# Three weight remainders of the differential attention's loop, taken by VectorE instead of GpSimd

## What was changed

POOL's `split` goes with its three calls. On DVE, iterations 5 to 8 of the loop each end with half a remainder, 128x1024 (columns 0 to 1023 of block n1+2 in iteration 5 and the other half in 6; the same for n1+3 in 7 and 8); the second half counts `lo_ready`. Behind the loop DVE takes the whole remainder of n1+4 with its own `split`, where it waited for POOL's.

```diff
@@ pool
-            def split(n):
-
-                pool.wait_ge(lo_ready, RING + n)
-                pool.wait_ge(hi_ready, n + 1)
-                pool.tensor_tensor(w_lo[:, n % RING, :], raw[:, n % RING, :], w_hi[:, n % RING, :].bitcast(F32),
-                                   ALU.subtract).then_inc(lo_ready, 1)
-
...
                 for h in range(3, DA_H):
                     head_norm(h)
-                    if h in (3, 5, 7):
-                        split(first["da_out"] + (h - 3) // 2 + 2)
@@ vector, da()
+                def split_part(n, part):
+                    dve.wait_ge(hi_ready, n + 1)
+                    at = slice(part * D, part * D + D)
+                    ins = dve.tensor_tensor(w_lo[:, n % RING, at], raw[:, n % RING, at], w_hi[:, n % RING, at].bitcast(F32),
+                                            ALU.subtract)
+                    if part:
+                        ins.then_inc(lo_ready, 1)
+
                 for i in range(4, DA_H + 3):
                     if i <= DA_H:
                         mix_maps(i - 1)
...
                     if i <= DA_H + 1:
                         head_normed(i - 2)
-                dve.wait_ge(lo_ready, RING + n1 + 5)
+                    if 5 <= i <= DA_H:
+                        split_part(n1 + 2 + (i - 5) // 2, (i - 5) % 2)
+                split(n1 + 4)
```

## The program it belongs to

```python
def _diff_attention(xn, w_in, q_gain, k_gain, lam, subln, w_out, lam_init):
    q, k, v = jnp.split(xn @ w_in, 3, axis=-1)
    q = _rms(q.reshape(B, T, H, 2, Dh), q_gain) * (Dh ** -0.5)
    k = _rms(k.reshape(B, T, H, 2, Dh), k_gain)
    ...
        s = jnp.einsum('bhmqd,bhmkd->bhmqk', qb, k)
        p = jax.nn.softmax(s + bias[None, :, None], axis=-1)
        a = p[:, :, 0] - lmbda * p[:, :, 1]
        return jnp.einsum('bhqk,bhkd->bhqd', a.astype(v.dtype), v)
    ...
    o = _rms(o, subln) * (1.0 - lam_init)
    return o.reshape(B, T, H * 2 * Dh).astype(xn.dtype) @ w_out
```

## The kernel as it stood

| | |
|---|---|
| median of 3 runs | 1442.01 us (1441.88 to 1442.16) |
| the profiled execution | 1445.4 us, its span 1443.6 us |
| granted TensorE clock, mean | 0.998 |
| HBM read | 251.13 MB |
| busy: PE, DVE, ACT, POOL | 98%, 63%, 50%, 9% of the span |
| DVE's remainders (L1265) | 226, 517.8 us |
| POOL's remainders (L1110) | 3, 13.8 us |

### Profiler output for the unedited kernel

One profiled execution on the slowest core, in us unless ns is written; L12 is line 12 of the kernel. 1 busy time (PEld: TensorE's weight loads), 2 busy tenths in 40 slices (PEclk: granted clock), 3 DMA queues, 4 the chain that ended last, 5 costly groups with the idle time before them and its releaser, 6 DMA issues.

```text
span 1443.6 us, 21403 instructions
## 1 busy us (share of the span) xinstructions
PE 1421.3 (98%) x7935; PEld 1199.9 (83%) x7935; DVE 904.3 (63%) x1073; ACT 722.3 (50%) x921; POOL 129.1 (9%) x111
## 2 busy tenths in 40 slices
PE   8999999999999999999999999999999989999999
PEld 7888888768888888888888778888888778888887
DVE  5666666767666676566644455666665776576564
ACT  5454555656444554444544444544445755354442
POOL 0000022441000010000100110000000152010000
PEclk9999999999999999999999999999999999999999
DMA  8665665325555556566654544665666312155552
GB/s 262 204 197 179 209 223 186 132 89 185 194 187 191 189 177 199 183 198 195 233 185 146 176 145 161 214 193 177 200 211 219 121 58 90 59 196 185 194 188 85
DMA packets 157627, 253.03 MB, mean 175 GB/s; under 512 B 9808, under 2 KB 101504, under 8 KB 157312
## 3 DMA queue, kind: packets, MB, share of 16 engines
q1 hardware_dynamic: 154736, 247.21, 52.4%
q10 hardware_dynamic: 2832, 5.01, 1.0%
HBM read 251.13 MB, written 1.05 MB: 175 GB/s over the span
## 4 chain that ended last, share of the span: by engine, by line
PE 91%; DVE 4%; ACT 2%; issue 1%; DMA 1%; SPq 0%; POOL 0%; DVEq 0%; ACTq 0%
PE bank L1948 26%; PE bank L1877 15%; PE bank L1878 15%; PE bank L1879 15%; PE bank L1952 14%; DVE w_lo L1265 1%; PE bank L1889 1%; PE bank L2331 1%; ACT w_hi L582 1%; DMA x<-in_x 1%; ACT room L759 1%; PE bank L2263 0%; DVE recip_lam L1458 0%; PE bank L1998 0%; DVE kT L1640 0%
## 5 line engine op out<-in xcount | busy, mean ns | idle before, releaser
L1265 DVE TENSOR_TENSOR w_lo<-raw,w_hi 128x2048 fp32r<-128x2048 f32 x226 | 517.8, 2292 | 343.1 <-ACT w_hi L582 342.5
L582 ACT ACTIVATE w_hi<-raw 128x2048 fp32r<-128x2048 f32 x229 | 437.3, 1910 | 224.1 <-PE bank L1952 143.3
L1948 PE MATMUL bank<-xT,w_hi 128*128 128x512 f32 (+1 forms) x1680 | 450.7, 390 | 0.0
L1948 PEld LDWEIGHTS bank<-xT,w_hi 128*128 128x128 f32 x1680 | 287.8, 189 | 40.3 <-DVE xT L1365 0.3
L1952 PEld LDWEIGHTS bank<-xT,w_lo 128*128 128x128 f32 x1680 | 248.5, 189 | 29.3
L1952 PE MATMUL bank<-xT,w_lo 128*128 128x256 f32 (+1 forms) x1680 | 257.7, 280 | 0.0
L1877 PE MATMUL bank<-w_hi,xT 128*128 128x512 f32 x508 | 204.2, 402 | 0.2 <-DVE xT L1837 0.2
L1879 PE MATMUL bank<-w_hi,xT 128*128 128x512 f32 x508 | 198.4, 391 | 0.0
L1878 PE MATMUL bank<-w_lo,xT 128*128 128x512 f32 x508 | 197.9, 390 | 0.0
L1879 PE MATMUL bank<-w_hi,hT_lo 128*128 128x512 f32 x500 | 194.6, 389 | 0.0
L1877 PE MATMUL bank<-w_hi,hT_hi 128*128 128x512 f32 x496 | 193.9, 391 | 0.0
(11 more groups left out here) (314 smaller groups left out, 1070.3 us busy)
## 6 DMA issues: line engine op xcount, KB each, us to landing
raw<-in_ffn_w_in SPq DMA_DIRECT2D x174, 512.0 KB, 4.7
raw<-in_ffn_w_out SPq DMA_DIRECT2D x88, 512.0 KB, 4.1
raw<-in_w_ff SPq DMA_DIRECT2D x64, 512.0 KB, 4.2
raw<-in_rt_w_in SPq DMA_DIRECT2D x48, 512.0 KB, 4.6
raw<-in_w_in SPq DMA_DIRECT2D x28, 512.0 KB, 4.8
raw<-in_da_w_in SPq DMA_DIRECT2D x24, 512.0 KB, 4.8
raw<-in_rt_w_out SPq DMA_DIRECT2D x16, 512.0 KB, 4.3
raw<-in_da_w_out SPq DMA_DIRECT2D x8, 512.0 KB, 4.0
```

Of the source, the lines that this page charges most:

```text
L582: act.activation(w_hi[:, n % RING, :], raw[:, n % RING, :], ACT.Copy).then_inc(hi_ready, 1)
L1265: dve.tensor_tensor(w_lo[:, n % RING, :], raw[:, n % RING, :], w_hi[:, n % RING, :].bitcast(F32), ALU.subtract).then_inc(lo_ready, 1)
L1948: return pe.matmul(out, hi[:, k, cols], mov, start=j == 0 and k == 0 and not tok, stop=j == 1 and k == 3)
```

## Expected

PE was taken as the bound, busy 98% of the span, so DVE and POOL count only where PE waits. Gains of 0.91 and 1.78, all else 0, took 2.69 from the median 1442.01: 1439.3 us, range 1438.5 to 1440.5.

## On the chip

About level: a run takes 0.2% less time than it did.

The changed kernel took 1439.78 us (median of 20 runs, 1438.95 to 1442.19), the kernel before 1442.07 us (20 runs, 1441.69 to 1446.80): ratio 0.998, 95% interval 0.9974 to 0.9985. The gain is small and real: 2.29 us by the medians, 2.74 us by the lowest times.

The account below looks back on a forecast made before the run.

Parts of the forecast that it names:

- The first hold: Iteration 6: DVE's small L1458, held 1.76 us by POOL's remainder, is freed; only 0.91 us comes back.
- The second hold: Iteration 8: L1458 held 1.77 us by POOL's remainder; freeing it brings head 7's turn on PE another 1.78 us earlier.
- The halves and the whole remainder: Remainders added to DVE in iterations 5 to 8 and behind the loop stand in its waits: cost 0.
- The bound of 0.09: Most that the half ahead of iteration 8 could delay the last mixing, in us; the forecast took 0.
- POOL's norms beside the mixing: Rival: norms of heads 4 and 6 hold DVE's mixing in iterations 6 and 8; gain 1.53, 1440.5 us; chance 0.05.
- The whole holds: Rival: both holds, iterations 6 and 8, come back whole; gain 3.53, time 1438.5 us; chance 0.10.
- DVE as the bound: Rival: halves and whole remainder lie on the path, in and behind the loop; 3.98 slower, 1446.0 us; chance 0.05.
- nothing at the end: Rival: the loop's shift is lost in some later wait, time 1442.0 us; chance 0.04.
- its 3.4 us above the median: The profiled execution of the kernel before was 3.4 us above the median, claimed as a whole and not in the loop.

Follow-up runs that it names:

- e1: The kernel before with only block n1+2's remainder moved to DVE, as two halves in iterations 5 and 6; 1440.99 us, ratio 0.9991 to the kernel before.
- e5: The changed kernel with one more half remainder on DVE in iteration 5; 1440.13 us, ratio 0.9986 to the kernel before.
- e2: The kernel before with only block n1+3's remainder moved to DVE, as halves in iterations 7 and 8; 1443.01 us, ratio 0.9994 to the kernel before.
- e4: The changed kernel with each of the four halves cut to 2 columns; 1439.96 us, ratio 0.9982 to the kernel before.
- e3: The kernel before with only block n1+4's remainder moved to DVE behind the loop; 1442.09 us, ratio 0.9995 to the kernel before.
- e12: The changed kernel with two more half remainders on DVE in iteration 7; 1442.88 us, ratio 1.0006 to the kernel before.
- e6: The changed kernel with one more half remainder on DVE in iteration 7; 1441.47 us, ratio 0.9989 to the kernel before.
- e11: The changed kernel with n1+2 back on POOL behind head 4's norm and n1+3 whole on DVE in iteration 8; 1439.54 us, ratio 0.9979 to the kernel before.
- e9: The kernel before with each of POOL's three remainders cut into four instructions; 1446.49 us, ratio 1.0023 to the kernel before.

## Afterwards

### Why the prediction was right

**The first hold, 0.91.** Measured within the whole change: iteration 6 went from 6.73 to 5.82 us. e1 gave 0.90 alone up to the turn. That the rest is absorbed by DVE's wait for the scores is shown twice: by e1, and from the other side by e5, where a half of 1.2 us in that place costs 0.22 up to the turn.

**The second hold, 1.78.** Head 7's turn stood 20.86 us behind iteration 5's start, now 18.18: 2.68 less, against 2.69 forecast. e2 gave 1.77 for this part alone, against 1.78.

**The halves and the whole remainder, 0.** e4 shows it for the halves, e3 for the whole one, and 1.13 us of wait are left ahead of the residual (1.1 forecast). The bound of 0.09 for the half ahead of iteration 8 was not used up: the half began 0.08 us before the normed head's pair ended (302.11 against 302.19), and the reciprocal behind it stood 4.11 us after the iteration's first score matmul, where it had stood 4.12 before.

**POOL's norms beside the mixing.** The rival had 0.96 us on the last mixing. In the changed kernel POOL's L1137 ran beside DVE's pair of 0.75 us at 304.37, and the pair was not held:

```profile
304.62 0.70 POOL L1137 TENSOR_TENSOR head_rstd<-meansq,neghalf 128x2 f32<-128x2 f32 x1
```

Not every overlap with a small POOL instruction costs DVE time. The Trainium skill, SBUF — State Buffer, section "Who interferes with whom", has a DVE instruction with two SBUF inputs and a GpSimd instruction that reads SBUF shut each other out for the whole instruction. The holds beside POOL's long instruction agree with it, this pair does not, and the measurement decides. It can also go the other way: in e12 the same L1137 started among DVE's halves, at 305.97, and took 1.56 us instead of 0.70. What is different beside the pair stays open.

**The whole holds, DVE as the bound, nothing at the end.** e1 speaks against the first. e6 shows that DVE is indeed the bound ahead of iteration 8: head 7's turn came 1.04 us later for one half more. The changed kernel just fits. And the shift did reach the end: it is 3.48 at the loop's last residual and 3.48 at the end of each of the next four stages (0.77 of it from before the loop).

**What missed: how the profiled execution stood to the median.** I wrote that its 3.4 us above the median lay "as a whole and not in the loop". Not in the loop was right, as a whole was not: 2.7 of them were the lower clock between 1170 and 1210 us. It did no harm only because I took the difference from the median. The medians differ by 2.29, not by 2.69, so the forecast of 1439.3 came out 0.5 low; the interval of the ratio, 2.2 to 3.7 us, holds both. I put this down to scatter outside the loop: the stretch ahead of the loop's scores, the same in all kernels, ended between 279.88 (e6) and 281.62 (e12) in the profiled executions. No run shows which part of the 0.4 us is which.

### What to carry to other kernels

An instruction's cost can show on another engine: look for a tiny instruction that is sometimes almost nine times longer than usual (1.99 us instead of 0.23), and for what ends when it ends. This kernel has one more such place, which no run here tries: in its last mixer DVE's L1788 (128x512, at 1183.93) took 1.66 us, where its neighbours of that size take 0.68 or 0.69, beside a POOL instruction of 1.90 us (L1216, at 1183.14), and PE waited 1.63 us for it. Before an offload to GpSimd is given up, ask what it lies across; moved behind the mixing it was free (e11), and cut into pieces in the same place it was worse (e9). Price added work by the wait that it stands in: the same half remainder more cost 0, 0.22 and 1.04 us in iterations 8, 5 and 7 of one loop.

### What the hardware showed that I had not expected

Cutting POOL's long instruction into four did not free DVE sooner; each of DVE's next instructions was held by the next piece (1.93 and 2.08 us in all, instead of 1.76 and 1.77). And idle time on PE can have a second price: behind 2.06 and 2.26 us of it the granted clock fell to 0.58 and 0.66 over the next 3.4 and 4 us, for another 1.4 and 1.5 us; behind 1.73 us in the same place it did not. In the last mixer the same idle stretches cost the kernel before 2.7 us in its profiled execution, and the changed kernel nothing in its own.
